# The second MLP's down projection as seven block products interleaved with the next group's up products

**Trace summary.** One profiled execution on the slowest core, in us unless ns is written; L12 is line 12 of the kernel. 1 busy time (PEld: TensorE's weight loads), 2 busy tenths in 40 slices (PEclk: granted clock), 3 DMA queues, 4 the chain that ended last, 5 costly groups with the idle time before them and its releaser, 6 DMA issues.

```text
span 2848.3 us, 36228 instructions
## 1 busy us (share of the span) xinstructions
PE 2763.3 (97%) x14580; PEld 2212.4 (78%) x14580; DVE 1524.1 (54%) x2045; ACT 883.3 (31%) x1380; POOL 1036.2 (36%) x574
## 2 busy tenths in 40 slices
PE   7999999999999999999999999899999999999998
PEld 4888887788888888776888566667887888888876
DVE  4853244653333333554999743897567444444443
ACT  5001124432111013455221356764024322332233
POOL 1433323444444444343222114000434444444452
PEclk9999999999999999999999999999999999999999
DMA  8531114233111113244133100001331211221113
GB/s 314 187 110 44 38 38 140 83 95 92 49 51 44 52 52 97 89 126 115 38 92 104 60 1 1 2 2 47 132 111 45 60 48 42 60 60 45 45 51 112
DMA packets 256835, 211.64 MB, mean 74 GB/s; under 512 B 23707, under 2 KB 241322, under 8 KB 256298
## 3 DMA queue, kind: packets, MB, share of 16 engines
q1 hardware_dynamic: 253658, 201.12, 22.9%
q10 hardware_dynamic: 3024, 8.39, 0.8%
HBM read 187.46 MB, written 20.97 MB: 73 GB/s over the span
## 4 chain that ended last, share of the span: by engine, by line
PE 79%; DVE 15%; ACT 3%; issue 2%; POOL 1%; DMA 0%; SPq 0%; ACTq 0%; DVEq 0%; POOLq 0%
PE PS L1057 14%; PE PS L1647 11%; PE PS L1624 10%; PE PS L1287 10%; DVE MB L2775 6%; PE PS L1334 6%; PE PS L1344 6%; PE PS L1303 5%; PE PS L1573 3%; PE PS L1041 3%; PE PS L1480 2%; PE PS L1538 2%; PE PS L1678 1%; DVE STEP L2877 1%; PE PS L1511 1%
## 5 line engine op out<-in xcount | busy, mean ns | idle before, releaser
L886 POOL TENSOR_TENSOR WLO<-RAW,WHI 128x1024 fp32r<-128x1024 f32 x112 | 269.9, 2410 | 475.1 <-ACT WHI L1788 475.0
L873 POOL TENSOR_TENSOR WHI<-RAW,ZERO 128x1024 fp32r<-128x1024 f32 x80 | 155.2, 1940 | 688.0 <-PE PS L1057 236.2
L1057 PE MATMUL PS<-H,WHI 128*128 128x512 f32 x864 | 270.7, 394 | 2.9 <-ACT CX L1716 1.3
L1057 PE MATMUL PS<-L,WHI 128*128 128x512 f32 x864 | 267.4, 391 | 0.0
L1057 PE MATMUL PS<-H,WLO 128*128 128x512 f32 x864 | 266.8, 390 | 0.0
L1788 ACT ACTIVATE WHI<-RAW 128x1024 fp32r<-128x1024 f32 x112 | 118.7, 1060 | 467.3 <-PE PS L1287 187.2
L999 POOL TENSOR_TENSOR QLO<-QRAW,QHI 128x512 fp32r<-128x512 f32 x122 | 158.2, 1298 | 253.1 <-ACT QHI L2120 253.1
L875 POOL TENSOR_TENSOR WLO<-RAW,WHI 128x1024 fp32r<-128x1024 f32 x80 | 211.7, 2647 | 6.3
L3070 DVE TENSOR_TENSOR X<-X,PS 128x2048 f32<-128x2048 f32 x56 | 128.1, 2287 | 151.9 <-PE PS L1647 151.8
L1287 PE MATMUL PS<-H,WHI 128*128 128x512 f32 x496 | 197.2, 398 | 5.0 <-POOL WLO L886 4.4
L1287 PE MATMUL PS<-H,WLO 128*128 128x512 f32 x496 | 194.4, 392 | 0.0
(11 more groups left out here) (408 smaller groups left out, 5830.2 us busy)
## 6 DMA issues: line engine op xcount, KB each, us to landing
RAW<-w_fc SPq DMA_DIRECT2D x96, 512.0 KB, 3.8
RAW<-w_in SPq DMA_DIRECT2D x62, 512.0 KB, 3.9
ADA<-w_ada SPq DMA_DIRECT2D x32, 512.0 KB, 5.0
QRAW<-w_ff SPq DMA_DIRECT2D x32, 512.0 KB, 4.3
DRAW<-w_ff SPq DMA_DIRECT2D x62, 256.0 KB, 2.7
RAW<-w_out SPq DMA_DIRECT2D x24, 512.0 KB, 3.7
ADA_FIRST<-w_ada SPq DMA_DIRECT2D x16, 512.0 KB, 10.4
X<-x_scratch SPq DMA_DIRECT2D x2, 4096.0 KB, 13.0
```

The source lines that it names most:

```text
L873: nc.gpsimd.tensor_add(WHI[j][:, 0:n], RAW[j][:, 0:n], ZERO[:, 0:1].to_broadcast([P, n])).then_inc(s_whi, 1)
L886: nc.gpsimd.tensor_sub(WLO[w % 2][:, :], RAW[w % 2][:, :], WHI[w % 2][:, :].bitcast(F32)).then_inc(s_w, 1)
L1057: last = mm(bank(b + t), wt[:, k, :], half(a, (k + at) % KC, t), start=(k == 0 and n == 0), stop=(k == KC - 1 and n == 2))
```

**Timings so far.**

| | us |
|---|---|
| median of 3 timed runs (2854.53 to 2855.1) | 2854.64 |
| the profiled execution, its own time | 2850.15 |
| its span, first to last instruction | 2848.3 |
| of it, the stage from group 0's u0 to the last up product | 2159.5 to 2782.3 |

**Reference program.**

```python
h2 = rmsnorm(x, mlp_norm_g[l])                                   # x: 1024 tokens x 1024
x = x + jnp.square(jax.nn.relu(h2 @ w_ff1[l])) @ w_ff2[l]        # w_ff1: 1024 x 4096, w_ff2: 4096 x 1024
return rmsnorm(x, final_norm_g)
```

**Patch.** For groups 1 to 13 the down projection is made with seven block products too. Both operands are cut in two by two: the hidden block into 128 rows by 512 tokens, the weights into 128 rows by 512 output columns. One product `pair_down(g, j)`, d0 to d6 here, is 4 x 3 = 12 matmuls into banks 0 to 3, and some accumulate on what the product before left there, so that DVE must read the four banks between any two of them. PE now does a cycle of 14 units of 12 matmuls: u0 of the next group, d0 of this one, u1, d1, ..., u6, d6. Up products of the cycles use banks 4 to 7. Group 0 keeps its plain down products, group 1's up products stand alone in front of the cycles, and groups 14 and 15 keep their plain end.

New work in each cycle: POOL makes four sums of down weights beside the four of up weights, and 14 low parts in place of 11; DVE does seven additions of 128 x 2048 in place of four (`down_read`), the sums T1 to T4 of hidden blocks, and seven low parts in place of four; ACT makes seven hidden high parts in place of four. The weights of the down products come in four raw tiles of 128 x 512, one of which is loaded twice a group. The block order of the activation sums in front of group 0 changes as well (indices 1 and 2, 5 and 6 swap places), and `F2H`, `F2L`, `RLQ` and the `U` tiles give way to `HH`, `HL`, `HV` (`HL` and `HV` are one buffer) and `PART`.

```diff
# TensorE; HIDDEN_LOW is lo1, lo22, lo11, lo2, lo3, lo4, lo21; added_before the addition of the product before
+            def pair_down(g, j):
+                n = down_unit(g, j)
+                pe.wait_ge(s_w, MLP2 + n + 1)
+                pe.wait_ge(q_read, dve_read(g, HIDDEN_LOW[j]))
...
+                for m in range(4):
+                    if m == 0:
+                        pe.wait_ge(s_evv, added_before(g, j))
+                    for p, (wt, a) in enumerate(((hi, ah), (hi, al), (lo, ah))):
+                        last = mm(bank(m), wt[:, m, :], a[:, :], start=(j in DOWN_FRESH and p == 0), stop=(p == 2),
...
# pair_unit, waits of u0 and u1 of a cycle
+                if j == 0 and 2 <= g <= LAST_G:
+                    pe.wait_ge(q_read, dve_read(g - 1, "t2"))
+                if j == 1 and 2 <= g <= LAST_G:
+                    pe.wait_ge(q_read, dve_read(g - 1, "lo4"))
...
+            for g in range(1, LAST_G):
                 for j in range(7):
+                    pair_unit(g + 1, j)
+                    pair_down(g, j)
# VectorE, cycle g, next group u = g + 1 (not the last cycle)
+                down_read(g, 0)
+                down_read(g, 1)
+                twelve_begun(u)
+                down_read(g, 2)
...
+                    hidden_value(u, "v11")
+                    down_read(g, 3)
+                    twenty_two_added(u)
+                    hidden_value(u, "v22")
+                    down_read(g, 4)
+                    hidden_value(u, "v12")
+                    hidden_sum(u, "t1")
+                    hidden_low(u, "lo1")
+                    down_read(g, 5)
+                    hidden_sum(u, "t3")
+                    hidden_sum(u, "t2")
+                    hidden_value(u, "v21")
+                    hidden_sum(u, "t4")
+                    hidden_low(u, "lo11")
+                    hidden_low(u, "lo3")
+                    down_read(g, 6)
+                    for name in ("lo22", "lo2", "lo21", "lo4"):
+                        hidden_low(u, name)
# a low part: lo11, lo22 and lo2 read the value from SBUF (src None), the others from PSUM
+                V.tensor_sub(HL[at][:, :], value(at) if src is None else bank(b + src),
+                             HH[at][:, :].bitcast(F32)).then_inc(q_read, 1)
# ScalarE, the same cycle; n is the unit d1, high(n + k) the high part of the weights of unit n + k
+                high(n)
+                hidden_high(g, "h21")
+                hidden_high(g, "h4")
+                high(n + 1)
+                high(n + 2)
+                first_copied(u)
...
+                part_copied(u, 1)
+                high(n + 9)
...
+                    hidden_relu(u, "r22")
+                    hidden_high(u, "h22")
+                high(n + 10)
...
+                    hidden_relu(u, "r12")
+                    high(n + 11)
+                    hidden_high(u, "h1")
+                    high(n + 12)
+                    hidden_high(u, "h3")
+                    hidden_high(u, "h2")
+                    hidden_relu(u, "r21")
+                    high(n + 13)
# GpSimd, the beginning of the cycle (sum 3 waits for sum 1; d1's weights are sum 3)
+                up_sum(u, 0)
+                up_low(u, 0)
+                down_sum(g, 0)
+                down_low(g, 0)
+                up_sum(u, 1)
+                up_low(u, 1)
+                down_sum(g, 1)
+                down_sum(g, 3)
+                down_low(g, 1)
...
# SyncE: the second up tile when u6's low part is made (j = 1)
+                    sp.wait_ge(s_w, MLP2 + up_unit(g - 1, 5 + j) + 1)
```

More of the change, by code:

```diff
@@ L535, in build @@
         PAIR_GROUPS2 = DFF // 256
[L536 to L550, removed]
+        PLAIN = (0, PAIR_GROUPS2 - 2, PAIR_GROUPS2 - 1)
@@ new lines, in build, with down_in @@
+        SUM_ORDER += [("u", PAIR_GROUPS2 - 1, i) for i in range(4)]
+        SUM_COUNT = {x: n + 1 for n, x in enumerate(SUM_ORDER)}
+        DOWN_ORDER = ["21", "12", "11", "21", "21", "22", "12"]
+        DOWN_SUM = {0: 0, 1: 3, 3: 1, 4: 2}
+        DOWN_TO = [(1, 1), (0, 1), (0, 0), (0, 1), (1, 1), (1, 0), (0, 0)]
+        DOWN_FRESH = (0, 2, 6)
+        HIDDEN_LOW = ["lo1", "lo22", "lo11", "lo2", "lo3", "lo4", "lo21"]
+        DOWN_LOADS = (ADA_STEPS - ADA_EARLY) // 4
+        def down_in(name, load):
+            return s_ada_in[DOWN.index(name)], 16 * (DOWN_LOADS + load)
@@ L559, in build @@
-        ACT_READS = ["p1", "rl0", "fh0", "rl1", "fh1", "rl2", "fh2", "rl3", "fh3"]
+        DVE_PLAIN = ["c12", "ft0", "fl0", "c22", "ft1", "fl1", "ft2", "fl2", "ft3", "fl3"]
+        ACT_PLAIN = ["p1", "u1", "rl0", "fh0", "u2", "rl1", "fh1", "rl2", "fh2", "rl3", "fh3"]
+        DVE_SUMS = ["c12", "v11", "c22", "v22", "v12", "t1", "lo1", "t3", "t2", "v21", "t4", "lo11", "lo3", "lo22", "lo2",
+                    "lo21", "lo4"]
+        ACT_SUMS = ["p1", "u1", "r11", "h11", "u2", "r22", "h22", "r12", "h1", "h3", "h2", "r21", "h21", "h4"]
@@ L561, in dve_read, with read_at @@
+        def read_at(plain, sums, g, what):
+            behind = sum(len(plain if v in PLAIN else sums) for v in range(g))
+            return behind + (plain if g in PLAIN else sums).index(what) + 1
         def dve_read(g, what):
-            return len(DVE_READS) * g + DVE_READS.index(what) + 1
+            return read_at(DVE_PLAIN, DVE_SUMS, g, what)
         def act_read(g, what):
-            return len(ACT_READS) * g + ACT_READS.index(what) + 1
+            return read_at(ACT_PLAIN, ACT_SUMS, g, what)
@@ L851, in _ @@
+            for i in range(6):
                 load_last(i)
-            sp.wait_ge(s_mm, MLP2 + unit(PAIR_GROUPS2 - 1, 1) + 1)
+            sp.wait_ge(s_mm, done(up_unit(PAIR_GROUPS2 - 1, 2)))
             n = VCOL["final_norm_g_2"]
@@ L1005, in _ @@
             x11, x12 = piece(QRAW[0], 0), piece(QRAW[0], 1)
             x21, x22 = piece(QRAW[1], 0), piece(QRAW[1], 1)
[L1007 to L1030, removed]
+            UP_FROM = [x11, x21, x11, x12, x21, x12, x22]
@@ new lines, in down_low, with up_alone @@
+            def down_low(g, n):
+                if n in DOWN_SUM:
+                    summed("d", g, DOWN_SUM[n])
+                unit_low(down_unit(g, n), raw[DOWN_ORDER[n]])
+            def up_alone(g):
+                up_sum(g, 0)
+                up_low(g, 0)
+                up_sum(g, 1)
+                up_low(g, 1)
+                up_low(g, 2)
+                up_sum(g, 2)
+                up_low(g, 3)
+                up_sum(g, 3)
+                for j in range(4, 7):
+                    up_low(g, j)
@@ new lines, in _ @@
+            high(3)
+            first_copied(0)
+            for k in range(4):
+                sum_high(5, k, half(X, 4 + k, 1), gain(4 + k))
+            high(4)
+            high(5)
+            for k in range(2):
+                act.wait_ge(e_t, SUM_AT[6, k])
+                sum_high(6, k, bank(4 + k))
+            part_copied(0, 0)
+            high(6)
+            for k in range(2, 4):
+                act.wait_ge(e_t, SUM_AT[6, k])
+                sum_high(6, k, bank(2 + k))
+            root(7, 6)
@@ new lines, in _ @@
+            quadrant_relu(0, 0)
+            quadrant_high(0, 0)
+            high(7)
+            part_copied(0, 1)
+            high(8)
+            quadrant_relu(0, 1)
+            quadrant_high(0, 1)
+            act.wait_ge(s_bc, 7)
+            A(MS2[:, :], bank(6, 2), ACT.Square).then_inc(s_ms2, 1)
+            high(9)
+            quadrant_relu(0, 2)
+            quadrant_high(0, 2)
+            high(10)
+            quadrant_relu(0, 3)
+            quadrant_high(0, 3)
+            for n in range(11, 15):
+                high(n)
@@ L2263, in final_root @@
+            quadrant_relu(g, 3)
+            quadrant_high(g, 3)
+            for i in range(n + 6, LAST_UNIT + 16):
+                high(i)
             def final_root(t, b):
@@ new lines, in hidden_low @@
+            def hidden_low(g, name):
+                b = up_base(g)
+                at, src = {"lo1": ("T1", 0), "lo11": ("F11", None), "lo3": ("T3", 3), "lo22": ("F22", None),
+                           "lo2": ("T2", None), "lo21": ("F21", 1), "lo4": ("T4", 2)}[name]
+                dve.wait_ge(q_sq, act_read(g, "h" + name[2:]))
+                if name == "lo11":
+                    dve.wait_ge(q_read, dve_read(g, "t1"))
+                elif name == "lo22":
+                    dve.wait_ge(q_read, dve_read(g, "t2"))
+                elif name in ("lo2", "lo4"):
+                    dve.wait_ge(q_read, dve_read(g, "t4"))
+                V.tensor_sub(HL[at][:, :], value(at) if src is None else bank(b + src),
+                             HH[at][:, :].bitcast(F32)).then_inc(q_read, 1)
```

735 lines of the change are left out of this document (467 added, 268 removed).

**Effect.** The edit cost 0.61% of the run time.

The changed kernel takes 2872.57 us (median of four runs, 2871.79 to 2873.22), the one before 2854.59 (four runs, 2853.67 to 2855.1): a ratio of 1.0061, interval 1.0048 to 1.0074. It is 18.0 us slower by the medians, and 23.0 by the two profiled executions (spans of 2871.3 and 2848.3).

A forecast was written before the change was run, and what follows sets the result against it. PE bounds the kernel before; after the change the order of hand-offs costs time. -35.4 (matmuls) + 48.0 (periods) + 10.9 (first cycle) + 1.6 (clock) + 0.2 (ends) = +25.3 us on 2854.64, so 2880, range 2856 to 2905.

The forecast's parts named there:

- twelve periods: Steady cycles: u1 starts 3.5 or 4.3 us late by who goes first; 4.0 taken, twelve times, +48.0 us.
- first cycle and its clock: First cycle after group 1's up products: u1 starts 10.9 us late, plus 1.6 us lost to a lower PE clock.
- the ends: u0 of group 15 waits 2.7 us for the last d6's addition, 2.5 us of earlier waits go: +0.2 us.
- The chain of a cycle: DVE and ACT from u5's end through d6's addition to next d0: 2.6 us late a cycle without the lock.
- The lock: DVE instructions with two SBUF inputs and POOL instructions exclude each other; who asks first goes first; lo11 delays what follows 0.9 us.
- The toss between lo2 and POOL: After d0 starts: POOL first makes u1 4.3 us late, lo2 first 3.5; 0.1 us decides, leaning to POOL.
- One addition between two products: DVE's addition between two down products takes 2.71 us with hand-offs and just fits the up unit's 2.72.
- The signs: Profile after: period 41.6 to 42.4 us, PE idle 2.8 before d0, two-SBUF-input low parts' mean above 1.0, POOL durations above 1.29.
- The products pay in full: Rival: the chain from u5 to d6's addition fits into 13.6 us, nothing waits, time 2819 us; chance 0.08.
- The lock costs nothing: Rival: DVE and POOL turns fall well, 2.6 us late a cycle, +7.1 us, so 2862 or some 2857; chance 0.15.
- The load is the bound: Rival: the weight tile's load takes 5.0 us, moving POOL's chain 1.0 a cycle, +12, so 2892; chance 0.13.
- The clock falls in every cycle: Rival: PE's clock drops after its idle time before d0 in each later cycle, +19 us, so 2899; chance 0.12.

The follow-up runs named there:

- e1: Changed kernel with lo11, lo22 and lo2 reading a PSUM bank in place of the SBUF value (output wrong): span 2867.7 us, period 40.80 against 41.27.
- e5: Changed kernel with each down product read by two additions over two banks, PE waiting for each half separately: span 2865.1 us, period 40.73.
- e8: e7 with two additions per down product in place of one: 2822.88 us, 0.9889 of the kernel before, period 38.08.
- e6: Changed kernel with ACT's high parts of three first-cycle weight blocks moved back among group 1's Relus and hidden high parts: span 2866.7 us.
- e4: Changed kernel with only DVE and ACT streams reordered (d5's and d6's additions, low parts, u6's Relu, h4, h21): 2838.48 us, 0.9934 of the kernel before.
- e7: e4 with e6's order and, in the last cycle, d4's addition ahead of the plain group's second low part: 2832.4 us, 0.9925 of the kernel before.
- e2: Changed kernel with POOL's eight weight sums a cycle on one column in place of 512: span 2876.1 us, period 41.95 to 42.0 in seven cycles.
- e9: Changed kernel with only d6's addition moved ahead of low parts lo11 and lo3 on DVE: span 2919.4 us, period 44.63 to 46.19.

**Why the prediction was right.**

The forecast was 2880 in a range of 2856 to 2905; 2872.57 lies in it and on the forecast side. By its terms, in us of the two profiled spans:

| term | forecast | measured |
|---|---|---|
| 156 matmuls | -35.4 | -35.4 (a unit still 2.72) |
| twelve periods | +48.0 | +42.9 (499.89 from u4 to u4; 456.96 for 14 units each) |
| first cycle and its clock | +12.5 | +10.9 |
| in front of the cycles | 0 | +0.9 |
| the ends | +0.2 | +3.7 |
| sum | +25.3 | +23.0 |

The medians differ by 18.0 and not by 23.0, because the profiled execution of the kernel before took 4.4 us less than its median.

**Where luck helped.** The way the time is lost is the one that was forecast, but its size was not. The chain lets d0 start 2.81 us late (19.13 after the end of u4, where six units need 16.32), which is 33.7 us over twelve cycles where the forecast has 48.0. That the twelve periods still come to 42.9 is due to two terms that the sum had at nothing: 0.38 a cycle at d0 to d3 (4.6 us) and three clock falls (4.7 us). The ends bring another 3.5 that it had not.

**The chain of a cycle** held step by step. In us after the end of u4, by the forecast's rule for a unit's end (d4's first matmul, 2434.59):

| | forecast | after |
|---|---|---|
| Relu r12 starts | 5.70 | 5.73 |
| d5's addition, start to end | 9.05 to 11.34 | 9.07 to 11.35 |
| T4 ends | 15.29 | 15.16 |
| POOL's low part of u1, start to end | 14.9 to 16.2 | 14.35 to 15.64 |
| lo11 ends | 16.8 | 16.19 |
| d0 starts (no lock: 18.94) | 19.8 | 19.13 |
| lo2 asks | 20.1 | 19.51 |
| POOL's low part of d1 asks | 20.0 | 19.57 |

**The lock** works as the forecast read it out of the earlier trace rows: lo11 ends 0.55 after POOL's instruction, and POOL's low part of d1 takes 0.5 more beside lo2. The Trainium skill has the rule ("SBUF — State Buffer", section "SBUF: two separate sides"), and the trace agrees: with one input from PSUM the same low part takes 0.68 beside a working POOL. e1, which takes only the second SBUF input away, shows that it costs 0.47 us a cycle. Its size was off: POOL came 0.55 us earlier than summed up, so lo11 lost 0.44 and not 0.9. The toss between lo2 and POOL, which the forecast put at 0.1 us and leaned to POOL, fell to DVE by 0.06. For DVE first the forecast had 3.5 late in place of its 4.0; with the smaller loss at lo11 and T4 0.13 earlier, d0 is 2.81 late.

**One addition between two products** "just fits" was wrong by 0.09 us. 0.20 + 2.29 + 0.14 brings d's first matmul in time, but the 0.08 by which a resumed PE is late with its second is hidden by nothing: each down product takes 2.81. The forecast had this among "others". It is 7.6 us of PE's time over twelve cycles, of which the part at d5 and d6 lies where PE waits for the chain anyway. e5 and e8, where it goes, show that it comes from waiting for the whole four-bank addition.

**The clock** was forecast not to fall in the later cycles, with a fall in all of them as a rival at 19 us. It fell in three of twelve, 4.7 us.

**The signs** that the forecast named came in kind: the way of the chain, u0 to u4 without a gap, POOL durations above 1.29 us. Most of their sizes did not: a period of 41.27 (it said 41.6 to 42.4), 1.95 us of idle PE ahead of d0 (2.8), none ahead of u1 (up to 0.8), 7.6 in the first cycle (over 10), and a mean of 0.83 for lo11, lo22 and lo2 (above 1.0).

**The first cycle** has the right size at another place, which is luck. The forecast had u0 unhindered, d0 waiting for lo1 and u1 waiting for lo4. In fact u0 waits 7.6 us for T2, and runs at half the clock, after which d0 and u1 find all they need. The wait for T2 stands in the change's diff (`pair_unit`), and the forecast's account of this cycle leaves it out. u1 starts 35.1 us after group 1's u0, where the nine units between need 24.5. That is 29.7 after the end of group 1's u1, for which the forecast had 29.9. e6 shows that ACT's order is good for 3.8 us of it.

**The ends** were forecast at 0.2 and measured 3.7. The wait of u0 of group 15 for the last addition was in the sum (2.7, measured 2.5), and so were the 2.5 of waits that go away. Left out were a wait of 1.0 us of the last cycle's d5 for d4's addition, ahead of which the plain group's low part stands on DVE, and the clock: the seven units from u0 of group 15 take 20.75 us in place of 19.04, the first of them mostly at 1.2 GHz (granted clock 0.50 from 2784 to 2786.7). Some 0.8 is spread over smaller pieces.

**The rivals.** *The products pay in full*: not here, but e4, e7 and e8 show that in the cycles nothing but the order on DVE and ACT, and the long addition, stood against it. *The lock costs nothing*: no, by e1, though its 2.6 late a cycle (2861.7 in all, given once as 2861 and once as 2862) is nearer to the 2.81 of the chain than the forecast's 4.0. *The load is the bound*: the tile took 4.0 us (3.8 to 4.2), as summed up, and e2 frees POOL and is slower. *The clock falls in every cycle*: in three. What stays open is why in these three of twelve cycles that are otherwise alike; no run here tells it.

**What to carry to other kernels.**

When a change trades PE work for more hand-offs, write down one period as a chain of starts from rows of the trace, and compare it with the slack of one unit: here that chain gave each start within 0.15 us as far as T4. Then look for what stands ahead of the chain's instructions in each in-order stream. The work that another engine needs last belongs last, and an instruction that may be locked out belongs behind everything that is waited for. Moving one waiting instruction alone (e9) can cost more than the change itself; move the whole order by who needs what first (e4).

**What the runs showed that was not expected.**

- Freeing an engine made the kernel slower (e2): 0.7 us a cycle, by changing who asks first. Leads of 0.04 and 0.06 us decided turns worth 0.5 to 1.1 us.
- The clock by the idle time of PE ahead of a unit: behind 1.51 us (e1) it stayed at 2.4 GHz in all twelve cycles, behind 1.91 to 1.96 it fell in three of twelve (after), in five (e2) and in two (e6), behind 2.02 in one cycle of e5 it did not, and behind 3.5 (e9) it fell in all. So the idle time alone doesn't tell. In e8's first cycle, behind 1.99 us, the fall came only when PE had worked again for 1.2 to 1.6 us: 0.98 in 2237 to 2241, 0.50 in 2241 to 2243.6.
- One addition of 128 x 2048 (2.284 us) is shorter than two of 128 x 1024 (2.43), and yet the kernel with two is 9.5 us faster (e8 against e7), with PE resuming behind the first half: the periods give 6.6 of it.
